# The second half of the next pair's token gather, split around the transposes of the activations

## The diff under test

The function that gathers takes the chunks to do, in place of which half. The second half of a gather, chunks 4 to 7, is given in two calls: chunks 4 and 5 between the transposes of the mixing weights and those of the activations, chunks 6 and 7 behind the latter. The signal that the bank is full is still given once for each four chunks, after chunk 3 and chunk 7. The steps are otherwise as they were, and no work is added or left out.

```diff
-            def gather(i, b):
-
-                if b == 0:
+            def gather(i, chunks):
+
+                if chunks[0] == 0:
                     pe.wait_ge(sel_ready, i + 1)
                     pe.wait_ge(h_ready, 4)
-                for k in range(4 * b, 4 * b + 4):
+                for k in chunks:
                     for j in range(NT):
-                        mm = pe.matmul(bank[:, b, (k % 4) * P:(k % 4 + 1) * P], h[:, j, k * P:(k + 1) * P],
+                        mm = pe.matmul(bank[:, k // 4, (k % 4) * P:(k % 4 + 1) * P], h[:, j, k * P:(k + 1) * P],
                                        sel[:, j, :, :].rearrange("p e s -> p (e s)"),
                                        start=(j == 0), stop=(j == NT - 1))
-                mm.then_inc(gather_mm, 1)
+                if k % 4 == 3:
+                    mm.then_inc(gather_mm, 1)
...
                 weight_transposes(i)
+                if has_next:
+                    gather(i + 1, range(4, 6))
                 act_transposes(i)
                 if has_next:
-                    gather(i + 1, 1)
+                    gather(i + 1, range(6, KD))
```

More of the change, by code:

```diff
@@ L698, in pair_step @@
                 if has_next:
-                    gather(i + 1, 0)
+                    gather(i + 1, range(4))
                 gate_or_up(i, 1, 1)
@@ L714, in pair_step @@
                         mix(i, j, 0)
-            gather(0, 0)
-            gather(0, 1)
+            gather(0, range(4))
+            gather(0, range(4, KD))
             pe.wait_ge(pp_out, 2)
```

## What the kernel has to compute

```python
def hier_moe(h, w_rg, b_rg, w_re, b_re, w_g, w_u, w_d):
    ...
    x_buf = jnp.zeros((P, D), h.dtype).at[dest].set(h[tok])
    ...
    def run_block(args):
        xb, e = args
        return (jax.nn.silu(xb @ w_g[e]) * (xb @ w_u[e])) @ w_d[e]
    ...
    return jnp.zeros((T, D), h.dtype).at[tok].add(out_buf[dest] * wflat[order][:, None].astype(h.dtype))
```

## Where the time went without the edit

| what | value |
|---|---|
| median of 3 runs | 672.31 us (671.16 to 673.66) |
| the profiled execution: its time, its span | 672.7 us, 670.2 us |
| TensorE matmul busy | 637.4 us, 95% |
| VectorE, ScalarE busy | 151.4 us, 130.9 us |
| chain of work that ended last, share of TensorE | 87% (L639 34%, L653 17%, L678 10%, L623 9%) |
| L639, 1024 records: idle before | 0.0 us |
| 200 to 300 us: TensorE busy, granted clock, DMA | 98.66 us, 1.00, 404 GB/s |
| 500 to 600 us: TensorE busy, granted clock, DMA | 98.21 us, 1.00, 415 GB/s |
| gate, up, down slots: issue to landing, median | 8.6, 8.7, 7.4 us |

### Its profile

How to read it: one execution, slowest core, us unless ns; L and a number is a source line. 1 busy time by engine, 2 the same in 40 slices (tenths; PEclk the granted TensorE clock), 3 DMA queues, 4 the chain that set the end, 5 groups by cost and what they waited for, 6 DMA issues and landing times.

```text
span 670.2 us, 7784 instructions
## 1 busy us (share of the span) xinstructions
PE 637.4 (95%) x2816; PEld 282.1 (42%) x2816; DVE 151.4 (23%) x339; ACT 130.9 (20%) x263; POOL 42.5 (6%) x47
## 2 busy tenths in 40 slices
PE   7994999989999999999999999999999999999897
PEld 3452555454343434343434434343334434343345
DVE  1034575270221120211121120202112111202222
ACT  2043444231411111111101111111201111110130
POOL 3023422032000000000000000000000000000000
PEclk9997998979999999999999999999999999999999
DMA  8998830719999999999999999999999999995001
GB/s 269 299 237 309 340 164 17 296 50 384 376 381 374 423 399 419 418 403 422 411 424 408 422 408 422 406 410 423 406 423 404 424 405 424 409 409 231 0 17 47
DMA packets 35225, 223.06 MB, mean 333 GB/s; under 512 B 3715, under 2 KB 6347, under 8 KB 10636
## 3 DMA queue, kind: packets, MB, share of 16 engines
q1 hardware_dynamic: 32768, 220.48, 82.0%
q10 hardware_dynamic: 2268, 2.24, 1.5%
q0 software_dynamic: 176, 0.17, 0.5%
HBM read 221.80 MB, written 1.07 MB: 333 GB/s over the span
## 4 chain that ended last, share of the span: by engine, by line
PE 87%; DMA 7%; DVE 3%; ACT 1%; issue 1%; POOL 1%; DVEq 0%; ACTq 0%; POOLq 0%
PE bank L639 34%; PE bank L653 17%; PE bank L678 10%; PE bank L623 9%; DMA pg_space<-bias_scratch 5%; PE bank L742 4%; PE bank L498 4%; PE bank L664 2%; DVE wo_space L1290 2%; PE bank L412 1%; PE bank L586 1%; PE bank L455 1%; PE bank L479 1%; PE bank L468 1%; DMA bias_scratch<-qn_space 1%
## 5 line engine op out<-in xcount | busy, mean ns | idle before, releaser
L639 PE MATMUL bank<-ring,wo_space 128*64 128x512 f32 x1024 | 232.7, 597 | 0.0
L639 PEld LDWEIGHTS bank<-ring,wo_space 128*64 128x64 f32 x1024 | 69.2, 137 | 145.0 <-issue 143.0
L653 PE MATMUL bank<-ring,wo_space 128*64 128x512 f32 x512 | 113.4, 595 | 0.8 <-issue 0.8
L1268 DVE TENSOR_TENSOR xs<-xs,bank 128x512 f32<-128x512 f32 x64 | 43.9, 687 | 159.8 <-PE bank L678 159.8
L678 PE MATMUL bank<-wo_space 128*128 128x512 f32 x128 | 67.4, 630 | 0.8 <-ACT wo_space L927 0.8
L623 PEld LDWEIGHTS bank<-wo_space,qh_space 128*128 128x128 f32 x512 | 60.9, 192 | 7.6 <-issue 7.5
L653 PEld LDWEIGHTS bank<-ring,wo_space 128*64 128x64 f32 x512 | 35.8, 137 | 66.4 <-issue 64.6
L623 PE MATMUL bank<-wo_space,qh_space 128*128 128x128 f32 x512 | 62.4, 275 | 0.0
L412 PE MATMUL bank<-ring,xo_space 128*128 128x512 f32 x96 | 46.7, 641 | 0.0
L1272 DVE COPY wo_space<-bank 128x512 f32<-128x512 f32 x16 | 11.1, 691 | 153.9 <-PE bank L653 153.9
L909 ACT COPY wo_space<-bank 128x512 f32<-128x512 f32 x32 | 18.7, 585 | 121.8 <-PE bank L623 121.8
(11 more groups left out here) (165 smaller groups left out, 344.2 us busy)
## 6 DMA issues: line engine op xcount, KB each, us to landing
ring<-in_w_exp_gate SPq DMA_DIRECT2D x64, 1024.0 KB, 8.6
ring<-in_w_exp_up SPq DMA_DIRECT2D x64, 1024.0 KB, 8.7
ring<-in_w_exp_down SPq DMA_DIRECT2D x64, 1024.0 KB, 7.4
ring<-in_w_in SPq DMA_DIRECT2D x8, 768.0 KB, 15.8
wo_space<-in_w_out SPq DMA_DIRECT2D x4, 1024.0 KB, 35.0
pg_space<-in_w_ple_gate SPq DMA_DIRECT2D x1, 4096.0 KB, 14.8
pg_space<-bias_scratch ACTq DMA_DIRECT2D x1, 2048.0 KB, 36.1
xs<-in_x SPq DMA_DIRECT2D x2, 512.0 KB, 3.8
```

Source lines behind the costliest of these rows:

```text
L639: mm = pe.matmul(bank[e * SLOTS:(e + 1) * SLOTS, 2 + part, :], xTe[:, 4 * half + k, e * SLOTS:(e + 1) * SLOTS], w[e][:, k, :], start=(half ...
L653: mm = pe.matmul(bank[e * SLOTS:(e + 1) * SLOTS, 6 + n, :], actT[:, 2 * half + m, e * SLOTS:(e + 1) * SLOTS], w[e][:, m, n * 512:(n + 1) * ...
L1268: V.tensor_tensor(xn, xn, bank[:, 4 * j + n, :], ALU.add).then_inc(mix_added, 1)
```

## Measured

Run time went down by 1.6%.

The changed kernel took 659.79 us in the median (659.17 to 661.94, 4 runs) against 671.73 us before (669.56 to 673.66, 4 runs). By the medians it is 11.9 us faster (a quotient of 0.9822); the ratio on record is 0.9837, 95% interval 0.9800 to 0.9875, which is 8 to 13 us. The lines of the code moved: L639 is now L640, L653 L654, L664 L665, L670 L671, L678 L679, L1290 L1293 and L921, ScalarE's copy of the transposed activations, L924; L623 stayed.

A forecast was written before the change was run, and what follows sets the result against it. TensorE was taken to bound the loop over pairs. Filling its hole in the 15 pairs that gather for a next one was to save 6.0 to 8.2 us, taken as 7.2, giving 665.1 us, between 663.0 and 668.5.

The forecast's parts named there:

- That TensorE sets the time, and the change acts on its path: Loop over pairs: TensorE busy 98 of every 100 us; half a gather would close its one hole, before the activation transposes.
- The size per pair: Gain from first transposes to down products: 0.55 us by starts or 0.40 us by idle time, over 15 pairs.
- The reading by recorded idle time: Hole before the activation transposes taken as 0.45 us; minus 0.05 us of new waiting, 0.40 us gained per pair.
- the two readings: Per-pair gain by starts (0.55 us) and by recorded idle time (0.40 us); 6.0 to 8.2 us in all, 7.2 taken.
- The transposes were taken to need 0.58 us to the next start: Activation transposes: 0.58 us from start to start, and down products 1.57 us after them where nothing covers the copy.
- the 0.94 us got by halving the whole gather: Two gather chunks before the transposes: half of 1.88 us, starting at 411.70, with the transposes at 412.64.
- That ScalarE's copy would become a new wait of 0.05 us: Behind the transposes: only 0.94 us of gather covers the copy, TensorE free at 1.52 us against 1.57, so about 0.05 us waiting.
- That loads would not take the gain: Weight loads in the pairs: a slot lands 9 us after issue and is read some 20 us later, absorbing small lags.
- a slowdown to about 680 us: Rival: loads at 404 GB/s need 31.1 us per pair against about 30.6; called unlikely, with slower overall given 0.02.
- the term of the pairs: Gain summed over the 15 pairs that gather for a next one: 6.0 to 8.2 us, taken as 7.2.

## Looking back

### Why the forecast had the direction right and the size too small

**Main cause.** In each pair TensorE stood still ahead of the transposes of the activations, waiting for VectorE's product. Moving two of the gather's chunks into that hole shortened the stretch from the transposes of the mixing weights to the down products from 3.35 to 2.64 us. Over the 15 pairs that gather this is 459.19 - 448.50 = 10.69 us, of 11.9 us measured at first and 11.1 us measured again. Per pair, 0.61 us were the hole, measured between starts, and 0.10 us were time that the transposes need more when they come after a pause.

**That TensorE sets the time, and the change acts on its path: right.** With the hole filled by work of no use TensorE was busy for all of 400 us, and the kernel took 670.93 against 670.89 us. With only one chunk moved it gained 7.5 us, with two 11.1 us.

**The size per pair, forecast as 0.55 us by starts and 0.40 us by recorded idle time: wrong, and this is the step that failed.** It measured 0.713 us. Three things were in it:
- The reading by recorded idle time (0.45 us) should have had no weight. The transposes of the mixing weights have a record 0.44 us long, but when work follows them it starts 0.28 us after they do. The next product could have started at 411.69 and started at 412.30, so the hole was 0.61 us. The Trainium skill, Perfetto Trace Analysis, section Tensor Engine Instruction (MATMUL, LD_WEIGHTS), says that the profiler estimates the end of a product from its size and does not observe it. By that, idle time counted from such ends is no measurement of a hole, and the trace agrees (0.45 against 0.61 us). Averaging the two readings brought the forecast from 8.2 down to 7.2 us.
- The transposes were taken to need 0.58 us to the next start, and behind them 1.57 us to the down products, as when they come after a pause. Without a pause they need 0.48 us and 1.47 us. The rows show where the 0.10 us are: after a pause the weight load and the product start together, and without one the load starts 0.11 us ahead (403.50 and 403.61 us in the changed kernel). With three products of no use put into the hole, the load led by 0.06 us and the transposes took 0.53 us. From the start of the load the three agree, at 0.58 to 0.59 us to the next product. In the kernel before the load started at 412.30 us, together with its product:

```profile
412.30 0.55 PEld L664 LDWEIGHTS bank<-ident,wo_space 128*128 128x128 f32 x4 [0.68 <-DVE wo_space L1290]
```

- Two chunks ahead of the transposes took 0.89 us, not the 0.94 us got by halving the whole gather. A gather takes 0.10 us more where the down products follow it than where the transposes do: all four chunks took 1.88 us ahead of the down products and 1.78 us ahead of the transposes, two chunks 0.99 and 0.89 us. The half was charged with its share of that. The 0.10 us go with the change from products with 128x128 weights to products with 128x64 weights, and not with the gather. Two records of the products that add a pair's output (L678) show it in the kernel before: they take 1.05 us to the next start ahead of the gate and up products, whose weights are 128x64 (L639), and 0.96 us ahead of a gather, whose weights are 128x128 (L623):

```profile
400.35 1.13 PE L678 MATMUL bank<-wo_space 128*128 128x512 f32 x2
401.40 3.65 PE L639 MATMUL bank<-ring,wo_space 128*64 128x512 f32 x16
404.99 1.13 PE L678 MATMUL bank<-wo_space 128*128 128x512 f32 x2
405.95 1.95 PE L623 MATMUL bank<-wo_space,qh_space 128*128 128x128 f32 x16
```

With these three put right, the stretch is 0.28 + 0.89 + 1.47 = 2.64 us, as measured.

**That ScalarE's copy would become a new wait of 0.05 us: not seen.** No wait is recorded, and the half gather behind the transposes takes 0.99 us to the down products. That is the 0.89 us of a half and the 0.10 us by which the whole gather also took longer ahead of the down products (1.88 against 1.78 us); in the kernel before, the copy had ended 1.10 us ahead of these, so it was not late there. But it is tight: the copy ended at 404.88 us and the down products started 0.20 us later, and with all four chunks ahead, where nothing covers the copy, they also started 0.20 us after it. A wait hidden under the 0.10 us can't be told apart. With all four ahead the kernel was 3.9 us slower than before, 2.58 us of it in the pairs: what the one hole gave, the other took, and more.

**That loads would not take the gain: right.** The gate and up products never waited. The pairs now draw 421 GB/s from 200 to 600 us against 412 before, and from issue to landing a gate slot took 11.7 us in one execution and 9.8 in another, against 9.1. The 404 GB/s from which a slowdown to about 680 us was worked out were what the pairs drew and no limit: 12.6 MB in 29.9 us, a pair's time after the change, are 421 GB/s. That slowdown did not come.

**The range.** Of the 11.9 us, 10.7 are the pairs. They alone, taken from the 672.31 us that the forecast started from, give 661.6 us, so the range was missed by the term of the pairs, and not by the spread between runs. The other 1.2 us are within the spread of the kernel before, whose 23 runs went from 667.39 to 676.6 us. The profiles show one source of it: ahead of the pairs, in code that is the same, the same eight records of an output projection took 6.42 us at a granted clock of 0.83 (100 to 120 us) in one execution and 3.68 us at 1.00 in another. In the slower execution the clock was 0.60 from 115 to 120 us, so most of that stretch was at the lower of the clock's two levels, 1.2 GHz; in both executions TensorE had stood still for 1.19 us and then worked. With all four chunks ahead the clock was full there and low earlier, 0.86 from 60 to 100 us, and the pairs began 3.4 us later than in the changed kernel timed again. The Trainium skill, TensorE: Matmul & The Clock Gate, section What's actually happening, says that the point at which the clock changes varies from run to run of the same kernel. The traces agree, as the low stretches lie at different times in code that is the same, and the first pair began 3.2 us apart in two executions. The forecast's two readings gave gains of 6.0 and 8.2 us, and its range went to 9.3 us (663.0 against 672.31), which left too little room for a term that both had too small.

### What to carry to other kernels

Where TensorE waits in the middle of back-to-back products, measure the hole from start to start, with the spacing that the same instructions have where nothing is awaited, and take the spacing of each instruction with and without a pause before it from rows of its own. Independent work is worth most when split so that it covers both a wait before a dependent step and the copy after it: here no chunk, one, two and four chunks ahead gave 3.35, 2.90, 2.64 and 3.53 us (three chunks were not run). Idle time that goes away is no gain by itself; only useful work moved into it is.

### What the runs showed of the hardware

- 0.67 us of matrix products went into a hole that the record gives as 0.45 us and that is 0.61 us from start to start, with no change in time (0.9997, interval 0.9973 to 1.0022).
- A product after a pause costs more than its wait: four transposes of 128 x 128 in float32 (four records) took 0.58 us to the next start after a pause and 0.48 us without one. Their weight load started with them in the one case and 0.11 us ahead in the other.
- Going from products with 128x128 weights to products with 128x64 weights took about 0.10 us: a gather of 16 records lasted 1.88 us ahead of the latter and 1.78 us ahead of transposes, whose weights are 128x128.
- TensorE's row can show no idle time while it does wait: with one chunk ahead only the weight load's row had the wait, of 0.19 us.
